# Sample steps in another order between the prompt's attention units

### Which function is being tuned?

```python
def nsa_sample(q, kv_c, kv_s, kv_w, gates, comp, pool_cmp, pool_slc, win_buf, page_table):
    ...
    o_c, imp = nsa_cmp_attend(qg, t, kvc[:, :, 0], kvc[:, :, 1])        # compressed keys
    score = slc_importance(imp, nbp)
    ...
    _, idx = lax.top_k(score, k_top)                                     # blocks chosen by score
    ...
    s_past = jnp.einsum('bqkgd,bkqsd->bkgqs', qg, kg)
    s_new = jnp.einsum('bqkgd,bjkd->bkgqj', qg, k_new)
    ...
    p = masked_softmax(s, mask)
    o_s = (jnp.einsum('bkgqs,bkqsd->bqkgd', p[..., :nk].astype(vg.dtype), vg)
           + jnp.einsum('bkgqj,bjkd->bqkgd', p[..., nk:].astype(v_new.dtype), v_new))
    ...
    o_w = window_attend(qg, t, buf[:, :, 0], buf[:, :, 1], kpos_w)
    o = gates[:, :, 0] * o_c + gates[:, :, 1] * o_s + gates[:, :, 2] * o_w
```

### What does the change do?

Within each pair, the turn 0 of the pages stands ahead of the window scores, the turns 2 and 1 stand beside the window's maximum and exponential, the turn 3 and the turn of the window's probabilities (`st` 2) stand ahead of the second half of the scores, and an empty group stands between the last turn of probabilities and `sv`. There is one group more in each pair, four in all.

```diff
         for p in range(NPAIR):
             groups += [[("t", ("sc", p))], [("ec", p)], [("nc", p)], [], [("t", ("si", p))]] + ([[]] if p == 0 else [])
             groups += [[("s2", p), ("t", ("kt", p, 4))], [("s3", p), ("t", ("kt", p, 5))]]
-            groups += [[("t", ("sw", p))], [("mw", p), ("t", ("kt", p, 0))], [("ew", p), ("t", ("kt", p, 2))], [("t", ("ss", p, 0))],
-                       [("t", ("kt", p, 1))], [("t", ("kt", p, 3))], [("t", ("ss", p, 1))], [("ms", p)], [("es", p)], [("t", ("st", p, 2))],
-                       [("t", ("st", p, 3))], [("t", ("st", p, 0))], [("t", ("st", p, 1))], [("t", ("sv", p))] + ([("load_pair", p + 1)] if p + 1 < NPAIR else [("load_w", 0), ("load_w", 1)]),
+            groups += [[("t", ("kt", p, 0))], [("t", ("sw", p))], [("mw", p), ("t", ("kt", p, 2))], [("ew", p), ("t", ("kt", p, 1))], [("t", ("ss", p, 0))],
+                       [("t", ("kt", p, 3))], [("t", ("st", p, 2))], [("t", ("ss", p, 1))], [("ms", p)], [("es", p)],
+                       [("t", ("st", p, 3))], [("t", ("st", p, 0))], [("t", ("st", p, 1))], [], [("t", ("sv", p))] + ([("load_pair", p + 1)] if p + 1 < NPAIR else [("load_w", 0), ("load_w", 1)]),
                        [("store_pair", p)]]
```

### What does the profiler show before the change?

How to read it: one execution, slowest core, us unless ns; L and a number is a source line. 1 busy time by engine, 2 the same in 40 slices (tenths; PEclk the granted TensorE clock), 3 DMA queues, 4 the chain that set the end, 5 groups by cost and what they waited for, 6 DMA issues and landing times.

```text
span 933.9 us, 20476 instructions
## 1 busy us (share of the span) xinstructions
PE 896.8 (96%) x7594; PEld 813.0 (87%) x7594; DVE 520.7 (56%) x1501; ACT 414.1 (44%) x1063; POOL 287.4 (31%) x497
## 2 busy tenths in 40 slices
PE   6999999999999999999999999999999999999997
PEld 6999999999999999999988788768877787878885
DVE  4656332422323375565656787676777758745443
ACT  6443221225444201111566666665765667733221
POOL 0123222222225444534144262424322626210000
PEclk9999999999999999999999999999999999999999
DMA  8654413315240544232869058715504142334331
GB/s 229 166 200 147 143 56 141 125 67 122 72 145 28 143 125 120 87 97 68 211 176 242 3 175 275 243 46 140 160 2 132 57 141 75 111 119 147 131 118 67
DMA packets 85220, 117.91 MB, mean 126 GB/s; under 512 B 12930, under 2 KB 67506, under 8 KB 84546
## 3 DMA queue, kind: packets, MB, share of 16 engines
q1 hardware_dynamic: 71666, 73.12, 27.5%
q0 software_dynamic: 10224, 36.20, 11.7%
q10 hardware_dynamic: 3232, 7.28, 2.1%
HBM read 91.50 MB, written 32.02 MB: 132 GB/s over the span
## 4 chain that ended last, share of the span: by engine, by line
PE 83%; DVE 5%; issue 4%; ACT 4%; DMA 2%; POOL 2%; ACTq 0%; DVEq 0%; SPq 0%; POOLq 0%
PE psum L601 9%; PE psum L602 8%; PE psum L603 8%; PE psum L1886 7%; PE psum L1765 5%; PE psum L1742 4%; PE psum L1907 3%; PE psum L1906 3%; PE psum L1905 3%; PE psum L1743 3%; PE psum L852 2%; PE psum L854 2%; PE psum L853 2%; ACT p_P L1995 2%; PE psum L588 2%
## 5 line engine op out<-in xcount | busy, mean ns | idle before, releaser
L601 PE MATMUL psum<-a_whi,f_xhi 128*128 128x256 f32 (+1 forms) x672 | 194.6, 290 | 1.6 <-DVE f_xlo L1077 1.4
L602 PE MATMUL psum<-a_wlo,f_xhi 128*128 128x256 f32 (+1 forms) x672 | 189.9, 283 | 0.0
L603 PE MATMUL psum<-a_whi,f_xlo 128*128 128x256 f32 (+1 forms) x672 | 189.5, 282 | 0.0
L1995 ACT ACTIVATE p_P<-psum,p_nb 128x640 f32<-128x640 f32 (+7 forms) x224 | 124.2, 561 | 45.6 <-DVE p_nb L2067 39.0
L601 PEld LDWEIGHTS psum<-a_whi,f_xhi 128*128 128x128 f32 x672 | 127.0, 189 | 4.0 <-DVE a_wlo L577 1.8
L602 PEld LDWEIGHTS psum<-a_wlo,f_xhi 128*128 128x128 f32 x672 | 127.3, 189 | 0.0
L603 PEld LDWEIGHTS psum<-a_whi,f_xlo 128*128 128x128 f32 x672 | 127.1, 189 | 0.0
L754 POOL DMA_DIRECT2D h_scratch<-a_hst x93 | 50.8, 548 | 232.7 <-DVE a_hst L1137 119.1
L1765 PE MATMUL psum<-f_ident,p_P 128*128 128x128 f32 x656 | 100.1, 277 | 1.6 <-ACT s_KTw L1945 0.7
L1765 PEld LDWEIGHTS psum<-f_ident,p_P 128*128 128x128 f32 x656 | 77.5, 142 | 8.4 <-DVE p_PT L1933 1.8
L2067 DVE CUSTOM_DVE_ANT_0 psum<-psum,p_near 128x256 f32<-128x256 f32 (+7 forms) x96 | 64.6, 673 | 33.7 <-PE psum L1743 28.1
(11 more groups left out here) (339 smaller groups left out, 2166.5 us busy)
## 6 DMA issues: line engine op xcount, KB each, us to landing
a_wraw<-in_w_in SPq DMA_DIRECT2D x24, 512.0 KB, 4.2
h_scratch<-a_hst POOLq DMA_DIRECT2D x72, 128.0 KB, 3.6
s_SG<-in_cache_nsa_slc SPq DMA_DIRECT2D x64, 128.0 KB, 2.3
p_qd<-q_scratch SPq DMA_DIRECT2D x16, 384.0 KB, 7.4
a_xraw<-in_x_prompt SPq DMA_DIRECT2D x8, 512.0 KB, 7.3
s_MK<-in_cache_mem SPq DMA_DIRECT2D x8, 512.0 KB, 8.9
s_WG<-in_cache_nsa_win SPq DMA_DIRECT2D x8, 512.0 KB, 5.0
mix_scratch<-p_zt POOLq DMA_DIRECT2D x8, 512.0 KB, 3.6
```

Source lines behind the costliest of these rows:

```text
L601: nc.tensor.matmul(out, hi, wh, start=first, stop=False)
L602: nc.tensor.matmul(out, hi, wl, start=False, stop=False)
L603: return nc.tensor.matmul(out, lo, wh, start=False, stop=last)
L1995: nc.scalar.activation(dst, s_view(s), ACT.Exp, bias=nb[:, g % NNB:g % NNB + 1], scale=1.0 if s[2] == 3 else -1.0, accum_out=ssum[:, par[i ...
```

### How long did it take before?

| | |
|---|---|
| time, median of 3 runs (lowest to highest) | 934.05 us (933.94 to 935.58) |
| the profiled execution: its time / its span | 935.69 us / 933.9 us |
| TensorE busy with matmuls, share of the span | 896.8 us, 96% |
| VectorE busy | 520.7 us, 56% |
| ScalarE busy | 414.1 us, 44% |
| GpSimd busy | 287.4 us, 31% |
| mean granted TensorE clock | 0.996 of full speed |
| TensorE's share of the chain that ended last | 83% |

### Did it help?

Change in run time: +0.47%.

The changed kernel took 939.03 us (median of 6 runs, 938.14 to 940.46) against 934.52 us of the kernel before (median of 6): ratio 1.0047, 95% interval 1.0035 to 1.0059. It became slower by 0.47%. The profiled execution has a span of 937.2 us.

A forecast was written before the change was run, and what follows sets the result against it. TensorE was taken to bound the stretch of the sample's steps, so only gaps in its work could be gained. 934.05 - 2.0 - 1.2 + 1.0 gave 931.9 us, between 928.0 and 936.5 us.

The forecast's parts named there:

- the readers of freshly copied keys get one more step of distance: Score matmuls of line 1749: one more step between copy and reader was expected to remove both waits, 2.0 us.
- The two waits of the score matmuls: Line 1749 stood still 1.1 us on freshly copied page keys and 0.9 us on window keys; both expected gone, 2.0 us.
- The 1 us taken back for new waits: Copies of all later turns fall elsewhere among the prompt's chunks; new waits of some tenths were likely, 1 us added back.
- A gap behind the long exponential: Pair 1, line 1839 waited 1.27 us for a bank behind ScalarE's exponential of 1088 scores; this gap can stay.
- half of 2.4 us: The turn of the window's probabilities lost 2.4 us; half was counted as gained, entered as 1.2 us.
- The forecast's strongest way to a slower time: A turn waits for the long exponential in each of four pairs, the clock falling each time: about 939 us.
- Nothing counted for the clock: Mean granted clock 0.97 over 65 us, some 2 us lost in the old kernel; no gain from it was counted.
- The late weight splits: Four more groups move the splits, at 780.1 to 825.1 us, by about 9 us; the projection has room.

### Why was the prediction wrong?

**The outcome and its main cause.** 931.9 us were forecast, within 928.0 to 936.5, and 939.03 us came. The reordering brought the first turn of the cached pages closer to the loads that it reads: TensorE asked for the second pair's pages 15.5 us after their first load was issued, and all sixteen were there only after 19.0 us. It stood still for 3.5 us, in the third pair for another 1.2 us, and ran at half clock behind the longer wait. When each turn waited for its own four pages only (the finer wait), with the new order kept, the kernel took 931.28 us; with nothing but this turn moved in the old order it took 939.26 us.

**The step that failed: the sum held no term for what the moved turn itself reads.** The forecast argued that the readers of freshly copied keys get one more step of distance, and took every turn as free to move. A turn is a reader too. It waited for the last of sixteen loads, issued over 17.3 us, and the old order met that last landing almost exactly: the turn ran 19.3 us after the first issue. A wait that no row shows can be one that has some 0.2 us to spare. The old trace would have told it: the issue of the loads ended 17.3 us after it began, one load took 2.3 us in the median from issue to landing, and the turn started at 19.3 us.

**The two waits of the score matmuls, 1.1 and 0.9 us, would go: right in the row, wrong in the sum.** Both are gone from their line. But 2.3 us of waits for copies of keys, 1.1, 0.7 and 0.5 us, now stand ahead of other chunks of the PSUM rotation, where the old order had 1.6 us of waits for copies of keys or window scores. So such waits fell from 3.6 to 2.3 us, by 1.3 us and not by 2.0. The 1 us taken back for new waits pointed that way.

**A gap behind the long exponential could stay, half of 2.4 us counted: that one can stay was right, the half was not.** In the old order the turn of the window's probabilities waited in the second and the fourth pair, 2.4 us. These two waits are gone; the turn that now follows the exponential waits in the first and the third pair instead, 2.0 and 0.6 us. With the empty group moved to right behind the exponential these waits vanished, others of 2.4 us came, and the time stayed: 938.40 against 939.03 us, and 931.17 against 931.28 us with the finer wait. The forecast's strongest way to a slower time, waits behind this exponential in all four pairs, gave about 939 us; that the measured time is the same is luck, since the loss came from the loads.

**Nothing counted for the clock: wrong, but not the main term.** In the traced execution the mean granted clock of 590 to 655 us fell from 0.97 to 0.92, an estimated 0.05 x 65 = 3.3 us more lost than before; the fall behind the loads cost 2.4 us. With the turn of the pages alone moved, the mean stayed at 0.97 and the kernel was as slow, at 939.26 us, with 5.2 us of waits on the loads.

**The late weight splits had room: right.** They started between 791.9 and 828.4 us, against 780.1 and 825.1 us before, and no listed TensorE wait names them.

**A gain was there behind the stall, but hardly from the forecast's terms.** With the finer wait the new order took 931.28 us (ratio to the kernel before 0.9962, 0.9950 to 0.9973) and the old order 933.75 us (0.9988, 0.9976 to 1.0000). In these two traces all listed TensorE waits from 545 to 780 us add up to 8.4 us in the new order and 12.5 us in the old. The largest part of the difference is a wait that the forecast's rows left out: in the old order the products with the prompt's values (line 1886 of the kernel before) stood still for 2.2 us with the finer wait and 2.7 us without it, put down to issue, and the list of the new order has no such wait. The two were run at different times and on different chips, and no run tells which of the other moved turns brings the difference.

### What carries over to other kernels?

Before a step is moved up, look at both its sides: when its own input lands, above all a load that shows no wait today, and when its readers run. Lay the issue of the load beside the first reader, and take the difference as the slack that a move may use. A wait for the sum of sixteen loads makes the first reader wait for the last of them; a counter for each four gave the new order 7.7 us here, and the old order, which did not wait for its loads, at most 2.2 us.

### What did the runs show of the hardware?

The sixteen loads of 128 KB with an address read from a table were issued in 17.3 us, one about every 1.1 us, while one landed in 2.1 us (median of the changed kernel). So here the issue, more than the transfer, set when the last was there, 19.0 us after the first issue. The Trainium skill, page "DMA: Bandwidth & Descriptors", section "Anatomy of one DMA — SWDGE (gpsimd) path", states about 2.0 us of fixed time for a DMA issued from GpSimd, and by its fit 128 KB would take about 2.3 us in all (an estimate from the page's figures). These loads, issued from SyncE, took 1.9 us at least and 2.1 us in the median of the changed kernel, 2.3 us in that of the kernel before: near that figure, though not from the same engine.

The same standstill did not always cost clock. TensorE stood still for 2.03 us behind the exponential in the changed kernel, and the granted clock was 0.82 in the stretch of 4 us in which the standstill ends and 0.75 in the next. With the finer wait it stood still for 2.02 us in the same place, and the clock stayed at 1.00 in both stretches. What decides between them no run here shows.
